# Rotating the queries inside the scores' contraction, and letting GpSimd wait for TensorE's tiles itself

### What does this kernel compute?

```
proj = h @ w_in                              # -> q_a, kv_a, conv, gmlp, pool and gate columns
q = (rmsnorm(q_a) @ w_q_b).reshape(B, L, 8, 64 + 32) * SOFTMAX_SCALE
q_nope, q_pe = q[..., :64], q[..., 64:]
q_pe_rot = axial_rope(q_pe, row, col)        # x1*cos - x2*sin, x1*sin + x2*cos, on pairs of columns
k_pe_rot = axial_rope(k_pe, row, col)
attn = blocked_attention(q_nope, (q_pe_rot, q_pe), concat(kn, kn_c), (k_pe_rot, ctx_kpe), concat(vv, v_c))
...                                          # conv, gmlp and pooling branches
merged = sum(gate_b * branch_b)              # four branches, sigmoid gates from proj
x = x + g1 * rmsnorm(merged @ w_out)
up = depthwise_conv(h2 @ ffn_up)
x = x + g2 * rmsnorm((silu(gate) * val) @ ffn_down)
```

### What does the change do?

GpSimd waits for `set_full` itself and then raises `w_used` (`release`), at the point where it reuses the last slot of a tile; the raises by ScalarE and VectorE go, and GpSimd's loops are partly unrolled for it. In attention the rotated part is no longer added up by VectorE: the queries' 32 rows are multiplied by the cosines and the 32 swapped rows by the signed sines, in one operation straight from PSUM, and both halves stay, as rows 64 to 127. The rotated keys are copied to rows 96 to 127 as well, and the scores' contraction over 128 rows adds the two. The PSUM set of the queries is handed back by VectorE after that operation, no longer by ScalarE. The last `tap` of a pair moves behind the expansion of the next.

```diff
--- before.py
+++ after.py
@@ -121,9 +121,9 @@
 BRANCH_SPLIT = tuple(sum(n for _, n in BRANCH_CHUNKS[:b + 1]) for b in range(4))
 SPLIT_ORDER = (0, 1, 2, 3, 6, 7, 8, 9, 4, 5)
 
+P1_USE = (0, 0, 0, 0, 1, 1, 1, 1, 2, 2, 3, 3, 4, 4, 5, 5)
 MERGE_PLAN = ((0, 0, None), (2, 0, 0), (1, 0, None), (3, 0, 1), (0, 1, None), (2, 1, 2), (1, 1, None), (3, 1, 3))
-GATE_LAST_SLOT = tuple((3 * b + 1) % SLOTS for b in range(4))
-BRANCH_LAST_SLOT = tuple((3 * b + 2) % SLOTS for b in range(4))
+MERGE_LAST = {3 * (i // 2) + 1 + i % 2: (s, half) for i, (s, half, _) in enumerate(MERGE_PLAN)}
 
 SQ_PRE, SQ_P1, SQ_OUT, SQ_DOWN, SQ_LAYER = 0, 8, 13, 21, 21
 NSUM, NDIAG, NINV = 6, 6, 4
...
@@ -481,19 +482,21 @@
                 pool.wait_ge(w_split[s], ring_round(L, phase, nth + 1) + r)
                 pool.sem_inc(raw_empty[s], 1)
 
-            def split_linear(L, phase, rounds, first=0):
-                with pool.Fori(0, rounds - first) as r:
-                    for s in range(SLOTS):
-                        split(L, phase, r, first, s, TILES)
+            def release(L, phase, s, k, slot):
+
+                pool.wait_ge(set_full[s], set_use(L, phase, s, k + 1))
+                pool.sem_inc(w_used[slot], 1)
 
             for s in range(SLOTS):
                 pool.sem_inc(w_used[s], 1)
 
             with pool.Fori(0, DEPTH) as L:
 
-                for s in range(SLOTS):
-                    split(L, "p1", 0, 0, s, TILES, 1)
-                split_linear(L, "p1", P1_BLOCKS // SLOTS, 1)
+                for n in range(P1_BLOCKS):
+                    if n >= 2 * SLOTS and n % 2 and n != 9:
+                        t = (n - 5) // 2
+                        release(L, "p1", P1_SET[t], P1_USE[t], n % SLOTS)
+                    split(L, "p1", 0, n // SLOTS, n % SLOTS, TILES, 1 if n < SLOTS else None)
 
                 pool.wait_ge(conv_in, 2 * L + 1)
                 pool.sem_inc(pool_steps, 1)
@@ -506,12 +509,62 @@
                         pool.tensor_tensor(conv_acc[:, 0, 0:CLEN], conv_acc[:, 0, 0:CLEN], dst, ALU.add)
                         pool.drain()
                 pool.sem_inc(conv_done, 1)
+                for s in range(SLOTS):
+                    if s % 2:
+                        t = P1_TILES - 2 + s // 2
+                        release(L, "p1", P1_SET[t], P1_USE[t], s)
+                    split(L, "merge", 0, 0, s, TILES)
+
+
                 with pool.Fori(0, DC) as d:
-                    for b, n in enumerate(MERGE_SIZES):
-                        split(L, "merge", d * MERGE_ROUNDS, b // SLOTS, b % SLOTS, n)
-                split_linear(L, "out", OUT_BLOCKS // SLOTS)
-                split_linear(L, "up", UP_BLOCKS // SLOTS)
-                split_linear(L, "down", DOWN_BLOCKS // SLOTS)
+                    for b in range(SLOTS, len(MERGE_SIZES) + SLOTS):
+                        if b - SLOTS in MERGE_LAST:
+                            s, half = MERGE_LAST[b - SLOTS]
+                            release(L, "merge", s, d * 2 + half, b % SLOTS)
+                        split(L, "merge", d * MERGE_ROUNDS, b // SLOTS, b % SLOTS, (MERGE_SIZES + MERGE_SIZES)[b])
+
...
+                def down_round(r, nth, after=None):
+                    for s in range(SLOTS):
+                        if after is not None and s in after:
+                            release(L, *after[s], s)
+                        split(L, "down", r, nth, s, TILES)
+
+                down_round(0, 0, {1: ("up", 2, FFC // 2 - 1), 3: ("up", 3, FFC // 2 - 1)})
+                with pool.Fori(0, 5) as r:
+                    down_round(r, 1)
+                down_round(0, 6, {1: ("down", 3, 0)})
+                with pool.Fori(0, DOWN_BLOCKS // SLOTS - 7) as r:
+                    down_round(r, 7)
+                release(L, "down", 3, 1, 3)
 
 
         @block.tensor
@@ -724,10 +777,11 @@
                     pe.wait_ge(set_empty[s], use(s, i // 2) + 1)
                     if j == 0:
 
+                        pe.wait_ge(q_nope, (L * N_PAIRS + p) * 2 + (hd + 1))
                         pe.wait_ge(q_ready, (L * N_PAIRS + p) * 2 + (hd + 1))
                         pe.wait_ge((k_ready, k2_ready)[hd], L * N_PAIRS + p + 1)
                     if j < 4:
-                        pe.matmul(ps[:, 2 * s, :], q_rot[0:QK, hd, j * P:(j + 1) * P], k_t[0:QK, hd, 0:DEC_SEQ],
+                        pe.matmul(ps[:, 2 * s, :], q_rot[:, hd, j * P:(j + 1) * P], k_t[:, hd, 0:DEC_SEQ],
                                   start=True, stop=True)
                         last = pe.matmul(ps[:, 2 * s + 1, 0:PAST], q_raw[0:QK, hd, SAMPLE0 + j * P:SAMPLE0 + (j + 1) * P],
                                          k_t[0:QK, hd, DEC_SEQ:KEYS], start=True, stop=True)
@@ -1015,8 +1069,6 @@
 
                     s = P1_SET[t]
                     full(L, "p1", s, uses[s])
-                    if t >= 3:
-                        ac.sem_inc(w_used[(2 * t + 1) % SLOTS], 1)
                     uses[s] += 1
                     return s
 
@@ -1071,13 +1123,10 @@
 
                 def expanded_q(p, hd, use, k):
 
-                    n = L * N_PAIRS + p
                     ac.wait_ge(set_full[hd], use(hd, k) + 1)
                     ac.activation(q_raw[:, hd, 0:SEQ], region(hd, 0), ACT.Copy, scale=SOFTMAX_SCALE)
-                    ac.activation(q_raw[:, hd, SAMPLE0:SAMPLE0 + DEC_SEQ], region(hd, 1), ACT.Copy, scale=SOFTMAX_SCALE)
-                    ac.activation(q_rot[0:QK_NOPE, hd, :], region(hd, 1, 0, QK_NOPE), ACT.Copy, scale=SOFTMAX_SCALE).then_inc(q_part, 1)
-                    ac.wait_ge(q_part, n * 2 + (hd + 1))
-                    ac.sem_inc(set_empty[hd], 1)
+                    ac.activation(q_raw[:, hd, SAMPLE0:SAMPLE0 + DEC_SEQ], region(hd, 1), ACT.Copy, scale=SOFTMAX_SCALE).then_inc(q_part, 1)
+                    ac.activation(q_rot[0:QK_NOPE, hd, :], region(hd, 1, 0, QK_NOPE), ACT.Copy, scale=SOFTMAX_SCALE).then_inc(q_nope, 1)
 
                 def expanded_kv(p, use, k):
 
@@ -1175,7 +1224,6 @@
                 def merge_step(d):
                     for b, (s, k) in enumerate((s, k) for s, k, branch in MERGE_PLAN if branch is None):
                         ac.wait_ge(set_full[s], set_use(L, "merge", s, k + 1) + d * 2)
-                        ac.sem_inc(w_used[GATE_LAST_SLOT[b]], 1)
                         if b == 3:
                             load_ada(L, 1, d)
                             keep_ada(s, mod[:, bass.ds(d * ADA_TRIO + ADA, ADA_TRIO), :]).then_inc(mod_ready, 1)
...
@@ -1230,8 +1276,6 @@
                             hi_part(0, 0)
                             hi_part(1, 1)
                         ac.wait_ge(set_full[j], set_use(L, "up", j, 1) + i)
-                        if not first or j == 3:
-                            ac.sem_inc(w_used[(2 * j + 1) % SLOTS], 1)
                         if j == ada_set and keep is not None:
                             if keep == "rows":
                                 load_ada(L, ADA_TRIOS + trio[0] + 1, trio[1])
...
@@ -1550,6 +1592,8 @@
                     dv.tensor_copy(k_t[64:96, hd, KEYS:NKEY], kpe_raw[64:96, 0:SEQ])
                 dv.drain()
                 dv.tensor_copy(k_t[64:96, 1, 0:DEC_SEQ], k_t[64:96, 0, 0:DEC_SEQ])
+                for hd in range(2):
+                    dv.tensor_copy(k_t[96:P, hd, 0:DEC_SEQ], k_t[64:96, 0, 0:DEC_SEQ])
                 rms(L, "p1", 0, 2, Q_LORA, diag)
                 dv.drain()
                 rms(L, "p1", 1, 2, KV_LORA, diag_kv)
@@ -1654,10 +1698,11 @@
                     n = L * N_PAIRS + p
                     for hd in range(2):
                         dv.wait_ge(q_part, n * 2 + (hd + 1))
-                        sample = slice(SAMPLE0, SAMPLE0 + DEC_SEQ)
-                        rotate(q_rot[64:96, hd, :], q_raw[64:96, hd, sample], q_raw[96:P, hd, sample])
-                        dv.drain()
-                        dv.sem_inc(q_ready, 1)
+                        dv.scalar_tensor_tensor(out=q_rot[QK_NOPE:P, hd, :], in0=region(hd, 1, QK_NOPE, P), scalar=SOFTMAX_SCALE,
+                                                in1=rope[QK_NOPE:P, :], op0=ALU.mult, op1=ALU.mult).then_inc(q_ready, 1)
+                        dv.wait_ge(q_ready, n * 2 + (hd + 1))
+                        dv.wait_ge(q_nope, n * 2 + (hd + 1))
+                        dv.sem_inc(set_empty[hd], 1)
                     dv.wait_ge(set_full[0], use(0, k + 1) + 1)
                     dv.tensor_copy(k_t[0:QK_NOPE, 1, :], line(0, NKEY, 64, P)).then_inc(k2_ready, 1)
                     dv.wait_ge(k2_ready, n + 1)
@@ -1697,7 +1742,7 @@
                         if i + 1 < 10:
                             max_item(p, i + 1, use)
                         normalise_item(p, i)
-                        if expand_next:
+                        if expand_next and i < 9:
                             tap(p * 10 + (i + 1))
                         if between is not None:
                             between(i)
@@ -1705,6 +1750,7 @@
                             head_out(p, 0, use)
```

(40 more changed lines are left out.)

### Where does the old version spend its time?

How to read it: one execution, slowest core, us unless ns; L and a number is a source line. 1 busy time by engine, 2 the same in 40 slices (tenths; PEclk the granted TensorE clock), 3 DMA queues, 4 the chain that set the end, 5 groups by cost and what they waited for, 6 DMA issues and landing times.

```text
span 2592.4 us, 44906 instructions
## 1 busy us (share of the span) xinstructions
PE 2366.6 (91%) x14854; PEld 2193.2 (85%) x14854; DVE 1733.5 (67%) x2350; ACT 675.1 (26%) x1429; POOL 1340.5 (52%) x1254
## 2 busy tenths in 40 slices
PE   6897889999997999999969889899999799999996
PEld 5894547999996999999969745599999699999986
DVE  7658775544578787866683786555445888777566
ACT  1203433111122323333221144411111333333232
POOL 1458313556562566665535771065555356666552
PEclk9998989999997999999979989899999799999997
DMA  5120002333331333322203101033333123333221
GB/s 220 56 60 13 20 31 74 108 121 123 95 122 37 109 103 95 123 74 67 71 29 90 35 11 40 17 120 110 123 120 101 62 88 92 126 94 101 73 65 53
DMA packets 100492, 212.01 MB, mean 82 GB/s; under 512 B 10208, under 2 KB 17824, under 8 KB 100384
## 3 DMA queue, kind: packets, MB, share of 16 engines
q1 hardware_dynamic: 83680, 149.01, 19.4%
q10 hardware_dynamic: 16704, 61.64, 6.5%
HBM read 207.69 MB, written 2.92 MB: 81 GB/s over the span
## 4 chain that ended last, share of the span: by engine, by line
PE 65%; DVE 15%; DVEq 9%; ACT 4%; issue 3%; DMA 2%; ACTq 1%; POOL 0%; SPq 0%; POOLq 0%
PE ps L538 45%; PE ps L882 8%; PE ps L754 3%; PE ps L558 2%; PE ps L700 2%; DVEq L1676 1%; DVE x L1426 1%; DVEq L1405 1%; PE ps L571 1%; DVE yb L1424 1%; DVE ada_part L1402 1%; PE ps L730 1%; DVE sq_sum L1330 1%; DVEq L1465 1%; DVEq L1391 1%
## 5 line engine op out<-in xcount | busy, mean ns | idle before, releaser
L475 POOL TENSOR_SCALAR w_hi<-w_raw 128x512 fp32r<-128x512 f32 x552 | 395.2, 716 | 1105.7 <-PE ps L538 230.2
L479 POOL TENSOR_TENSOR w_lo<-w_raw,w_hi 128x512 fp32r<-128x512 f32 (+2 forms) x576 | 773.9, 1345 | 83.0 <-issue 4.5
L538 PE MATMUL ps<-h_hi,w_hi 128*128 128x320 f32 x2688 | 618.5, 311 | 7.2 <-POOL w_lo L479 7.2
L538 PE MATMUL ps<-h_lo,w_hi 128*128 128x320 f32 x2688 | 613.5, 309 | 0.0
L538 PE MATMUL ps<-h_hi,w_lo 128*128 128x320 f32 x2688 | 613.4, 309 | 0.0
L538 PEld LDWEIGHTS ps<-h_hi,w_hi 128*128 128x128 f32 x2688 | 449.0, 188 | 11.2 <-POOL w_lo L479 9.9
L538 PEld LDWEIGHTS ps<-h_hi,w_lo 128*128 128x128 f32 x2688 | 450.3, 188 | 0.0
L538 PEld LDWEIGHTS ps<-h_lo,w_hi 128*128 128x128 f32 x2688 | 450.1, 188 | 0.0
L1402 DVE SCALAR_TENSOR_TENSOR ada_part<-ada_raw,cond,ada_part 128x384 f32<-128x384 f32 x448 | 344.0, 808 | 17.1
L1824 DVE SCALAR_TENSOR_TENSOR up_y<-up_x,par,up_y 128x644 f32<-128x644 f32 x176 | 196.3, 1156 | 88.6 <-ACT up_y L1256 80.7
L1844 DVE TENSOR_TENSOR a_lo<-act,a_hi 128x640 fp32r<-128x640 f32 x80 | 127.7, 1600 | 101.4 <-ACT a_hi L1278 98.2
(11 more groups left out here) (264 smaller groups left out, 3802.3 us busy)
## 6 DMA issues: line engine op xcount, KB each, us to landing
w_raw<-in_w_lin_dram SPq DMA_DIRECT2D x360, 256.0 KB, 2.6
ada_raw<-in_w_ada_dram ACTq DMA_DIRECT2D x32, 1536.0 KB, 6.4
w_raw<-in_w_merge_dram SPq DMA_DIRECT2D x144, 256.0 KB, 2.7
ada_pre<-in_w_ada_dram ACTq DMA_DIRECT2D x4, 2048.0 KB, 18.2
w_raw<-in_w_merge_dram SPq DMA_DIRECT2D x48, 128.0 KB, 2.1
pw<-in_w_pair_dram SPq DMA_DIRECT2D x8, 640.0 KB, 4.0
x<-in_x_dram ACTq DMA_DIRECT2D x8, 320.0 KB, 15.3
out_y_dram<-x SPq DMA_DIRECT2D x8, 320.0 KB, 2.2
```

What stands on the lines that cost most here:

```text
L475: pool.tensor_scalar(w_hi[:, s, 0:n * P], raw, 1.0, 0.0, ALU.mult, ALU.add)
L479: last = pool.tensor_tensor(w_lo[:, s, part], w_raw[:, s, part], w_hi[:, s, part], ALU.subtract)
L538: last = pe.matmul(ps[:, 2 * s + j, 0:HALF], w, a[:, j * HALF:(j + 1) * HALF], start=(k == 0 and i == 0), stop=(k == total - 1 and i == 2))
```

### What were the times without the change?

| what | value |
|---|---|
| median of 3 runs | 2596.18 us (2591.64 to 2598.8) |
| profiled execution, its own time | 2594.2 us |
| span of its trace | 2592.4 us |
| mean granted TensorE clock | 0.957 |
| TensorE matmuls busy | 2366.6 us (91%) |
| VectorE busy | 1733.5 us (67%) |
| GpSimd busy | 1340.5 us (52%) |
| ScalarE busy | 675.1 us (26%) |

### What did the forecast say?

TensorE, 91% busy, was taken to bound almost everything. From 2596 us, 5 came off for late split weights, 1 was added for GpSimd's unrolled code and last release, attention counted zero: 2592 us, range 2582 to 2604.

### Faster or slower?

Change in run time: +0.40%.

The changed kernel took 2605.06 us (median of 18 runs, 2597.63 to 2608.74) against 2592.68 us for the kernel before beside it (18 runs): ratio 1.0040, 95% interval 1.0031 to 1.0049. It is slower by 0.4%. The profiled execution took 2601.9 us, its span is 2600.1 us.

What follows compares the result with a forecast made beforehand.

Steps and rivals of the forecast that it cites:

- the ring part: Weight ring: GpSimd waits for finished tiles itself, returning only TensorE's late-weight time, about 9.9 us; half counted, 5 us.
- the mechanism at the first pair: Attention's first head pair: keys wait for VectorE until about 214.7, scores start 222.7 instead of 224.3; counted zero.
- the 9.53 us before the scores: Attention's first head pair: time TensorE was said to idle before its scores, 9.53 us.
- the one read of PSUM: Attention's setup: VectorE's six rotation operations for two heads become one PSUM read for each, some 1.7 us.
- One stretch of 20 us: Attention between head pairs: TensorE busy 19.70 of 20 us, so nothing is won there.
- The rival that was named: Attention's expansion and pooling wholly at half clock, 8 us more per layer, no weight-wait return: about 2609 us; slower given 0.15.

### Why was the prediction wrong?

2592 us were forecast, with a range of 2582 to 2604; 2605.06 us were measured, 0.40% above the kernel before. The main cause of the loss: since GpSimd takes its ring slots itself, it splits weights while VectorE computes the modulation sums that TensorE waits for (`ada`: fourteen operations of VectorE to a sum, which TensorE then multiplies by ones). The 448 operations of these sums went from 808 to 923 ns, TensorE's wait for them from 3.5 to 20.4 us, and TensorE's clock was down after the longest of these waits. With three waits added on GpSimd, which hold its splits back during a large part of merge's sums and of the first two in up, the same kernel took 2583.21 us, ratio 0.9959 (0.9947 to 0.9971) to the kernel before, instead of 1.0040 (1.0031 to 1.0049).

- **The step that failed** was that the ring part can do nothing but return time: "What that can return is only the time in which TensorE's linear tiles ran out of split weights". The return itself was sized rightly: 5 us were counted, and TensorE's waits for split weights fell from 7.2 to 1.6 us. But GpSimd's waits were read as idle time of an engine that is ahead, and so as free. They kept GpSimd off while VectorE worked. The ring part alone measured 1.0065 (1.0043 to 1.0087), 15 to 17 us slower: merge 3.5 and 4.1 us longer, up 5.3 and 5.2. Nor was the return kept once GpSimd was held: TensorE's waits for split weights were then 8.3 us.
- **In merge**, the old order made GpSimd wait for a signal that VectorE gave only after its sum, so that most of the sum's second half ran undisturbed. In the steady steps the longer sum (12.7 to 13.2 us against 10.7) cost nothing, since a step took 38.3 us either way; in the first step TensorE waited 3.70 and 4.12 us in the two layers instead of 0.98. That wait accounts for the first layer's 2.7 us; of the second layer's 6.8 us it is 3.1, and the other 3.7 are left for the clock (0.50 over the 10.2 us from 1697.0 us on, where the kernel before had 1.00 throughout). Making GpSimd wait for that sum brought merge from 306.0 and 308.6 back to 303.2 and 301.7 us.
- **In up**, VectorE came 3.7 us later to the end of its second sum, and TensorE 1.6 us earlier to the place where it needs it, both counted from the first matmul of up. The wait rose from 0.76 to 6.10 us; as 2.75 us of waits for split weights are gone, TensorE's idle time grew by 2.8 us of the first layer's 5.5, and the other 2.7 are left for the clock: it was 0.50 from 881.2 to 891.4 us, and TensorE worked for 7.3 of these. By the pace of its matmuls (a pair starts every 0.53 us there, every 0.29 us at the upper level) that costs about 3.3 us, an estimate. Two runs show it from both sides: with half of up's first sum left out up fell to 344.9 and 345.0 us, and with GpSimd held at both sums to 345.0 and 345.6, from 349.7 and 350.3. Holding it at the first sum alone only moved the collision to the second (14.94 us), and up stayed at 349.
- **In attention** nothing was counted as won, and the mechanism at the first pair was right: the keys waited for VectorE until 214.43 us (214.7 was forecast), took 5.10 us at the lower clock instead of 2.74, and the scores began 0.4 us earlier. Two rows were misread without effect on the sum: the 9.53 us before the scores are idle time of TensorE's weight loads (its matmuls idled for 9.0), and the one read of PSUM, for which some 1.7 us were counted, took 0.69 us. What was missed lies behind the first pair. One stretch of 20 us, with TensorE busy for 19.70, stood for the whole; from the first scores to merge TensorE idled in 29.1 of 192.4 us, at a clock of 0.90. With the attention part alone the kernel took 2587.54 us, ratio 0.9972 (0.9961 to 0.9983). The stretch from the first scores to merge was then 4.7 and 3.8 us shorter in the two layers, at a granted clock of 0.93 instead of 0.90 and 0.89; TensorE's idle time there is the same within 1 us. The size differs from run to run: in the six kernels with the new attention this stage took 206 to 212 us at a clock of 0.91 to 0.93, in the two with the old one 213 to 216 us at 0.89 to 0.90. Why the clock was better is not shown by a run. So the two parts, counted as 5 us won and nothing, were a loss of 15 to 17 us and a gain of some 7.
- **The rival that was named**, all of the expansion at half clock and no return from the ring, is not what happened: only the keys ran at the lower clock, the values and the pooling product took 2.84 and 2.32 us as before, and the ring did return its waits. That its time, about 2609 us, was not far off is luck. One that was missing is the one that happened: an engine off the critical path gets faster and slows another one.

Not tried: GpSimd never held, and the sums moved to another place in time or to another engine. Whether the ring part can gain anything stays open.

### What carries over to other kernels?

Before you let an engine run earlier, look at what its waits kept apart: list which engine runs beside it in those pauses, and whether the critical engine waits for that one. A pause of 12 us that looks idle may be what keeps two engines apart. After a change, compare the mean duration of operations that the diff does not touch; where they grow, look for who now runs beside them, and hold that engine with a wait on the very result that suffers. Then look once more: an engine that was held catches up later, and here it ran into the next sum (14.94 us) until it was held there too.

### What did the runs show of the hardware?

Operations of VectorE with both inputs in SBUF stretch beside GpSimd: one operation of a sum, on 128x384, took 603 ns at best and up to 1656 in the changed kernel, and the fourteen of one sum took 8.47 us with GpSimd still, 9.74 with it at work for the first 2.7 us, and 14.94 with it at work throughout. Operations with one input in PSUM did not: merge's product of a gate and a PSUM tile took 805 to 823 ns in both kernels, with GpSimd at work or not, and the rotation read from PSUM 694 to 697 ns, also while GpSimd's convolution ran; each of the three operations of the old rotation, on half as many partitions and from SBUF, took 682 to 686 ns with GpSimd idle and 1006 to 1969 ns with it at work for most of the operation. The Trainium skill, page "SBUF — State Buffer", section "Who interferes with whom", says that a VectorE instruction with two SBUF inputs contends with a GpSimd instruction that reads SBUF; these rows agree. So reading the queries from PSUM rather than from their copy put one operation in the place of three, and that one did not stretch.

A wait of TensorE can have a tail at the lower clock. Behind the 6.10 us of idle time in up the granted clock was 0.50, the lower of its two levels (1.2 GHz), from 881.2 to 891.4 us; TensorE was idle for the first 2.9 us of these and at work for the rest. After waits of 0.35 us (GpSimd held) and 1.40 us (half of a sum left out) at the same place it was 1.00. Waits of like length had different tails: in merge of the changed kernel 3.4 us at the lower level behind a wait of 3.70 us, 10.2 us behind one of 4.12 us, and in the kernel before 3.4 us behind one of 0.98 us. What sets the length is not shown by these runs.
